# First mixed tile ahead of its seven taps, up-projections three steps later, extra rows' norm behind the first row tile

### What does this kernel compute?

```python
# between the layers
x = rmsnorm(x, final_norm_g)
h = layer_norm(jnp.concatenate([meta, x], axis=1), ln_in_g, ln_in_b)   # 16 + 512 rows
p = h @ w_in[l]
# convolution branch, 31 taps for each of 1024 channels
c = p[..., :CONV_WIDTH] * jax.nn.sigmoid(p[..., CONV_WIDTH:])
c = causal_dwconv(c, conv_dw) + conv_dw_b
c = jax.nn.silu(layer_norm(c, conv_ln_g, conv_ln_b))
y_conv = c @ w_conv_out
# recurrent branch: its inputs are mixed with the previous position
p = p + (token_shift(p) - p) * mu
w = -jax.nn.softplus(-(w0 + jnp.tanh(xw) @ w_decay_up)) - 0.5
a = jax.nn.sigmoid(a0 + xa @ a_up)
```

### What does the change do?

Four things are changed. The first mixed tile is taken out of PSUM before the seven taps that stood ahead of it, and so for all 27. The up-projections stand three steps (blocks of six matmuls) later in the output projection. In the seam, the second half of the extra rows' norm, and the copies out of their transposes, stand behind the first row tile's work on VectorE and on ScalarE. And only one slab, not two, is prepared in the seam; the second one is prepared in the next block, in the order of that block's loop.

```diff
@@ -887,7 +887,7 @@
 
 
             const2_in = sem("const2_in")
-            first_slabs = w.ahead("conv_in")
+            first_slabs = w.ahead("conv_in")[:1]
             came = [sem(f"ent_rows_in{t}") for t in range(4)]
             added, gained, squared, centred, eased, rooted, normed = (sem("ent_" + n) for n in (
                 "added", "gained", "squared", "centred", "eased", "rooted", "normed"))
@@ -945,10 +945,12 @@
                     act.wait_ge(m_squared, 1)
                     nc.scalar.activation(of_meta[:, 3:4], of_meta[:, 2:3], ACT.Sqrt, scale=1.0 / D,
                                          bias=k0("eps", 1, EPS_LN)[0:META, :]).then_inc(m_rooted, 1)
-                    act.wait_ge(m_turned, 1)
-                    for k in range(KD):
-                        nc.scalar.activation(h[:, k, 0:META], bank(7)[:, META * k:META * k + META], ACT.Identity,
-                                             scale=pcol("ln_in_g", k), bias=pcol("ln_in_b", k)).then_inc(m_out, 1)
+
+                    def meta_out():
+                        act.wait_ge(m_turned, 1)
+                        for k in range(KD):
+                            nc.scalar.activation(h[:, k, 0:META], bank(7)[:, META * k:META * k + META], ACT.Identity,
+                                                 scale=pcol("ln_in_g", k), bias=pcol("ln_in_b", k)).then_inc(m_out, 1)
 
                     def rooted_variance(t):
                         act.wait_ge(eased, t + 1)
@@ -964,6 +966,8 @@
                             rooted_variance(t - 1)
                         act.wait_ge(gained, t + 1)
                         nc.scalar.activation(spare[1][:, :], y[t][:, :], ACT.Square, bias=one(minus, t), accum_out=one(var, t)).then_inc(centred, 1)
+                        if t == 0:
+                            meta_out()
                     rooted_variance(3)
 
                 @b.vector
@@ -973,11 +977,13 @@
                     dve.wait_ge(meta_in, 16)
                     L(v.tensor_reduce(of_meta[:, 0:1], xm, AX, ALU.add))
                     v.tensor_scalar(of_meta[:, 1:2], of_meta[:, 0:1], -1.0 / D, None, ALU.mult).then_inc(m_centred, 1)
-                    dve.wait_ge(m_rooted, 1)
-                    L(v.reciprocal(of_meta[:, 3:4], of_meta[:, 3:4]))
-                    dve.wait_ge(m_centred, 1)
-                    v.tensor_scalar(xm, xm, of_meta[:, 1:2], of_meta[:, 3:4], ALU.add, ALU.mult).then_inc(m_normed, 1)
                     dve.wait_ge(gain_in, 16)
+
+                    def normal_meta():
+                        dve.wait_ge(m_rooted, 1)
+                        L(v.reciprocal(of_meta[:, 3:4], of_meta[:, 3:4]))
+                        dve.wait_ge(m_centred, 1)
+                        v.tensor_scalar(xm, xm, of_meta[:, 1:2], of_meta[:, 3:4], ALU.add, ALU.mult).then_inc(m_normed, 1)
 
                     def scaled(t):
                         dve.wait_ge(came[t], 16)
@@ -998,6 +1004,8 @@
 
                     for t in range(4):
                         scaled(t)
+                        if t == 0:
+                            normal_meta()
                         easing(t)
                         if t:
                             normal(t - 1)
@@ -2092,7 +2100,7 @@
             LN, HEADS_UP = 2, 3
             of_heads = lambda i: k2("heads", 16, 16 * i)
 
-            key_steps = [(2 * m + s // 2, s % 2, 11 * m + 2 * s) for m in range(4) for s in range(4)]
+            key_steps = [(2 * m + s // 2, s % 2, 11 * m + 2 * s + 3) for m in range(4) for s in range(4)]
             step_at = {(OUT + p // 8, p % 8): (i, s) for i, s, p in key_steps}
 
             hi_at = -(-nc.sbuf_base // 32) * 32
@@ -2389,8 +2397,8 @@
                             convolve(13)
                     dve.wait_ge(zeroed, 4)
                     for i in range(MIX, GATE):
+                        mix(i)
                         convolve(7)
-                        mix(i)
                     convolve(len(taps))
                     gate(0)
                     dve.wait_ge(summed, 1)
```

### What does the profiler show before the change?

How to read it: one execution, slowest core, us unless ns; L and a number is a source line. 1 busy time by engine, 2 the same in 40 slices (tenths; PEclk the granted TensorE clock), 3 DMA queues, 4 the chain that set the end, 5 groups by cost and what they waited for, 6 DMA issues and landing times. The chain is left out here.

```text
span 2094.9 us, 36833 instructions
## 1 busy us (share of the span) xinstructions
PE 1936.0 (92%) x14716; PEld 1659.6 (79%) x14716; DVE 1322.9 (63%) x2057; ACT 906.1 (43%) x1384; POOL 705.6 (34%) x381
## 2 busy tenths in 40 slices
PE   7999999998899998699999996888899999999998
PEld 4787836675687876599999876788589999999786
DVE  2678758433799898589992674655421468887413
ACT  4324238433788887522233552253233343333313
POOL 2433300231021211243445312330145455555443
PEclk9999999999899999799999988999799989999998
DMA  5222210122999998223223214120132222222221
GB/s 186 90 81 77 85 61 2 51 86 97 404 363 379 367 371 322 98 92 122 91 91 113 81 41 126 29 37 8 42 132 91 81 79 85 98 85 99 71 100 51
DMA packets 91313, 260.08 MB, mean 124 GB/s; under 512 B 26320, under 2 KB 29536, under 8 KB 90528
## 3 DMA queue, kind: packets, MB, share of 16 engines
q1 hardware_dynamic: 87424, 247.90, 33.3%
q0 software_dynamic: 3744, 10.11, 1.4%
HBM read 239.10 MB, written 18.87 MB: 123 GB/s over the span
## 5 line engine op out<-in xcount | busy, mean ns | idle before, releaser
L1744 DVE TENSOR_TENSOR moe_wlo<-moe_ring,moe_whi 128x1024 fp32r<-128x1024 f32 x198 | 233.1, 1223 | 39.4 <-ACT moe_whi L1740 38.4
L562 PE MATMUL acc<-h_xhi,h_whi 128*128 128x264 f32 x816 | 234.2, 287 | 7.0 <-DVE h_xlo L462 3.7
L562 PE MATMUL acc<-h_xhi,h_wlo 128*128 128x264 f32 x816 | 234.1, 287 | 0.0
L562 PE MATMUL acc<-h_xlo,h_whi 128*128 128x264 f32 x816 | 233.8, 286 | 0.0
L401 POOL TENSOR_TENSOR h_wlo<-ring,h_whi 128x1024 fp32r<-128x1024 f32 x59 | 141.5, 2399 | 245.5 <-ACT h_whi L392 245.3
L1740 ACT ACTIVATE moe_whi<-moe_ring 128x1024 fp32r<-128x1024 f32 x198 | 205.9, 1058 | 41.2 <-PE acc L1801 21.6
L562 PE MATMUL acc<-ff_xhi,ff_wlo 128*128 128x258 f32 x672 | 190.7, 284 | 0.0
L562 PE MATMUL acc<-ff_xhi,ff_whi 128*128 128x258 f32 x672 | 190.7, 284 | 0.0
L562 PE MATMUL acc<-ff_xlo,ff_whi 128*128 128x258 f32 x672 | 190.1, 283 | 0.0
L562 PEld LDWEIGHTS acc<-h_xhi,h_whi 128*128 128x128 f32 x816 | 155.7, 191 | 8.5 <-DVE h_xlo L462 4.1
L2311 DVE SCALAR_TENSOR_TENSOR acc<-cp,par,acc 128x528 f32<-128x528 f32 x232 | 159.4, 769 | 0.0
(11 more groups left out here) (545 smaller groups left out, 5081.1 us busy)
## 6 DMA issues: line engine op xcount, KB each, us to landing
ring<-slabs SPq DMA_DIRECT2D x213, 512.0 KB, 3.5
moe_ring<-moe_slabs SPq DMA_DIRECT2D x204, 512.0 KB, 6.4
tok_rows<-h_tok SPq DMA_DIRECT2D x5, 512.0 KB, 4.1
h_spill<-x2r SPq DMA_DIRECT2D x1, 2112.0 KB, 9.3
v_spill<-rw_v SPq DMA_DIRECT2D x1, 2112.0 KB, 7.4
y_spill<-cp SPq DMA_DIRECT2D x8, 264.0 KB, 4.0
x2r<-h_spill SPq DMA_DIRECT2D x1, 2112.0 KB
x2r<-y_spill SPq DMA_DIRECT2D x1, 2112.0 KB
```

What stands on the lines that cost most here:

```text
L562: mm = nc.tensor.matmul(acc[j][0:rows, s, 0:t1 - t0], wp[:, at:at + rows], xp[:, t0:t1], start=(k == 0 and m == 0), stop=(k == kt - 1 and ...
L1744: tensor_tensor(wlo[u % AHEAD][:, :], ringm[u % RAW][:, :], whi[u % AHEAD][:, :].bitcast(F32), ALU.subtract).then_inc(w_lo[u % 2], 1)
```

### What were the times without the change?

| | |
|---|---|
| median of 3 runs | 2105.24 us |
| lowest, highest | 2101.94, 2108.37 us |
| profiled execution: its time, its span | 2096.68 us, 2094.9 us |
| mean granted clock of TensorE, share of full speed | 0.954 |
| busy: TensorE matmuls, VectorE, ScalarE, GpSimd | 92%, 63%, 43%, 34% |
| granted clock 835 to 863 us (seam) | 0.51 |
| granted clock 863 to 955, 955 to 1131 us (GLU tiles, mixed tiles) | 0.98, 0.98 |
| granted clock 1131 to 1183, 1183 to 1276 us (gate tiles, output projection) | 1.00, 0.91 |

### Did it help?

New time over old: 0.9956, so close to no change.

| | before | after |
|---|---|---|
| median of 20 runs each | 2103.06 us | 2093.26 us |
| lowest, highest | 2092.23, 2111.24 us | 2085.93, 2113.98 us |
| profiled execution: its time, its span | 2096.68, 2094.9 us | 2091.36, 2089.5 us |

The ratio is 0.9956 with a 95% interval of 0.9942 to 0.9971, so the change takes 6 to 12 us off, about 9.3 (0.0044 x 2103.06).

The account below looks back on a forecast made before the run. TensorE, busy 92% of the span, was taken as the bound, so only removing its idles or its feeding chain's pays. Terms -3.3 + 0 + 1.3 - 0.5 = -2.5 us gave 2102.7 us, 8 in 10 between 2096 and 2109.

Parts of the forecast that it names:

- The wait ahead of the third mixed tile: Mixed tiles: with the mix ahead of the seven taps, TensorE's one wait for a PSUM slot goes, -3.3 us.
- a risk of loss from new idles: Whole kernel: a lower granted clock after new idles, named only within the slower outcome of about 2112 us.
- What the mix order gives is not given back later: Later mixed tiles: they keep the order mix, seven taps, mix, so nothing of the 3.3 us is given back.
- The seam's row tiles: Seam: VectorE's 3.07 us idle goes, but the 2.7 us norm and 2.15 us copies come later; about 0, within 2.
- The second slab: Next block's start: GpSimd's half of the split ends after the first tile, a new TensorE wait, +1.3 us.
- The later up-projections: Output projection: about 2 of 3.19 us of TensorE's wait filled, but waits move to later keys and gated products; about -0.5.
- The strongest way to the other side: Row tile gains nothing, slab wait longer, key chain late (+2 each and more), lower clock: about 2112 us; slower outcome 0.07.

### Why was the prediction wrong?

The forecast was 2102.7 us, a gain of 2.5, "within 0.3%". The kernel took 2093.26 us, ratio 0.9956 (0.9942 to 0.9971), a gain of about 9.3 us, under the range of 2096 to 2109. About 2.2 of the 9.4 us between forecast and result are the base, since the median of before was 2105.24 us in 3 runs and 2103.06 in 20; the rest is the size of the gain. Every part acted where it was said to, but the terms of the mixed tiles and of the seam were mis-sized.

The main cause: the first mixed tile is taken out of PSUM at once, so TensorE no longer waits for a slot and no longer runs the tile behind the wait at the low clock. Over eight kernels with every combination of the parts, those with the new order are 0.0035 (7.3 us, give or take about 3) faster than those without, and in their traces the third mixed tile comes 5.84 us after the second, in all four, where it took 10.9 to 12.1 us in the four with the old order.

- *The wait ahead of the third mixed tile was priced at its idle, -3.3 us.* This step failed. The idle was 3.3 us, but the granted clock fell behind it, 0.68 of full speed over the next 10 us, which is a mixture of the two levels, 1.2 and 2.4 GHz. Blocks of six matmuls took 1.32 us instead of 0.73. The third tile took 11.91 us with the wait and 5.84 without: 6.1 us, of which 2.8 are the clock's. The Trainium skill, "TensorE: Matmul & The Clock Gate", section "What's actually happening", says that the clock is passed on in one of these two states, by how busy the array has been recently; the trace agrees, with matmuls 0.22 us apart behind the idle and 0.12 us apart later. The forecast knew of the clock and wrote it down only as a risk of loss from new idles, not as a gain from one that was taken away.
- *What the mix order gives is not given back later.* Right. After the first mix the order of work is the same in both, and the 24 tiles behind the third took 140.2 us after and 141.1 before. The 0.9 is not a cost that always goes with the old order: of the four kernels that had it two took 141.1 (5.88 us a tile instead of 5.84) and two, with the seam alone and with the later up-projections alone changed, took 140.2 as all four with the new order did. Why two were slower is not known. From the last mixed tile to the last gate tile all eight took 60.0 to 60.1 us.
- *The seam's row tiles give about 0, within 2 either way.* They gave 1.9 us, at the edge of that. The path was right: VectorE's first row tile starts at the landing of its rows, the extra rows' norm comes behind it, and ScalarE's copies of 2.16 us then hold the second tile's square. But that sum carried the norm at 2.7 us, its length in the trace of before, where GpSimd split two slabs beside it. With one slab the split was over, the norm took 0.80 us (2.65 in all four kernels with the old seam, 0.80 in all four with the new), and every row tile behind it came that much sooner: the seam took 25.15 to 25.21 us in four kernels with it, 27.00 to 27.09 in four without. Whether one slab less or the later place of the norm did it was not tried apart.
- *The second slab makes TensorE wait 1.3 us.* The wait came, but smaller: 0.35 us after the change and 1.1 us with the seam alone. In four traces it was 0.26 and 0.35 us where about 20 of the first tile's 48 matmuls ran at the low clock, and 1.07 and 1.08 where about 12 did: the later the tile ends, the less is left of the wait. From the block's start to the last gate tile the kernels with the mix order took 317.43 us with the new seam and 316.74 with the old, so 0.7 of the seam's 1.9 us were given back and 1.2 kept. In the times the seam's whole effect, 0.9 us give or take about 3, cannot be told from nothing.
- *The later up-projections are worth 0.5 us, since the waits move to the gated products.* The mechanism was right: the first wait fell from 3.19 to 0.99 us and waits for gated products rose from 0.5 to 5.1 us. The size stays open. The eight kernels give 1.3 us give or take about 3, and the projection took 88.0 to 92.5 us with the old steps and 85.9 to 91.0 with the new. TensorE's waits in it did not become less (7.7 us before, 8.8 after), and in both the granted clock fell at one place or another of it.
- *The strongest way to the other side*, losses of 2 us and more each at the seam and the key chain, did not come.

What stays open: in the traces the mix order is worth 6.0 us up to the last gate tile, the seam 1.2 and the later up-projections 1.0 (the mean of the projection's stretches, 90.0 against 89.0 us, which each scatter by more), so about 8 us, and the measured 9.3 (6 to 12) agrees with that. Against the 2.5 us of the forecast that is 2.7 more for the mix order, 2.5 more for the seam with its slab, and 0.5 more for the up-projections. But with the mix order alone the measured gain was 3.4 us (interval -0.6 to 7.6), and the change as a whole gained 10.7 us over the same kernel without the mix order (1.0007 to 0.9956). Whether the parts help each other or this is the scatter of the clock was not settled.

### What carries over to other kernels?

Price a wait of TensorE in a dense stretch by the distance between the ends of two tiles, not by its idle alone: here 3.3 us of idle cost 6.1 (5.1 to 6.3 in four traces). When a PSUM slot's reader shares its engine with filler work (here the convolution taps), put the reader first when a phase changes, even if the steady state is the same either way. And before an instruction's length is carried into a new schedule, look at what ran beside it: a VectorE norm took 2.65 us beside GpSimd's splits and 0.80 us without them.

### What did the runs show of the hardware that was not expected?

- The same kind of wait was followed by different stretches of low clock. Behind the same 3.3 us of idle ahead of the third mixed tile, the distance between the tiles was 10.94, 11.88, 11.91 and 12.13 us in four kernels. The first matmul behind it took 0.39 us and the next ones 0.28 in the first of these, 0.59 and 0.42 in the three others: in the first the matmuls slowed to 0.42 us only 0.9 us into the tile.
- Behind the seam, the first tile came out of PSUM 10.74 and 10.76 us after the block's start in two kernels without the seam's change and 11.43 and 11.44 in the two others, with the same instructions. So a part of the size of the seam's 0.7 to 1.9 us can be lost in a single trace, and is read from its own rows (the seam's 27.0 against 25.2 us) and from several kernels that differ in it alone.
- The recurrence's start took 30.3 and 30.5 us in the two kernels with both the mix order and the new seam, 26.8 to 27.5 in the six others. Its first 64 small matmuls ran at a low clock in those two (6.30 us against 3.34). With one trace of each kernel, whether this goes with the two parts together or is chance is not shown. Partly for that reason the spans of the two profiles differ by 5.4 us, where 20 runs put the gain at 9.3.
